# Load order, halves of the first weights, and idle transposes at the start of a decoder layer on 8 cores

### What does this kernel compute?

```python
hn = rms_norm(h, attn_norm_gain[layer])
proj = hn @ w_in[layer]                                    # 1024 -> 2304
qa, ka, va, qb, kb, vb = jnp.split(proj, SPLITS, axis=-1)  # 8 + 2 + 2 and 3 x 8 heads of 64
... # norm of q and k, partial rotary
oa, _ = banded_attention(qa, ka, va, WINDOW_A - 1, sinks)  # causal window of 128, with sinks
ob = dilated_attention(qb, kb, vb)                         # (window, dilation) (128,1) (512,4) (2048,16)
h = h + jnp.concatenate([oa, ob], axis=-1) @ w_out[layer]
hn = rms_norm(h, mlp_norm_gain[layer])
h = h + jnp.square(jax.nn.relu(hn @ w_up[layer])) @ w_down[layer]
```

### What does the change do?

Four things. The constants go behind w_in piece 5, and the masks behind the last x tile, into other buffers that are free until then (`v_b[:, 1]` and `mix[:, 1]`), with `masks` as a step of its own later; weight pieces 3, 4 and 5 are issued earlier. TensorE opens with 54 transposes of the identity in place of 30, and three groups of 12 more (`warm`) stand around the first half chunk. The second half of tile 0 is transposed behind the first half chunk, not ahead of it. Pieces 0 and 1 of w_in, which held the k columns and the v columns over the whole model dimension, hold all 256 columns over one half of the model dimension each; each is one load of 512 KB where there were two of 256 KB, and the first half chunk reads piece 0 alone.

```diff
-WARM_UP = 30
+WARM_UP, KEEP_WARM = 54, 12
...
-    steps += [("scale", 0), ("scale", 1), ("begin", 0), ("begin", 1)] + turn_x(0) + [("chunk", 0, 0)]
-    steps += [("piece", 0), ("piece", 1), ("squares", 0)] + turn_x(1) + [("chunk", 0, 1), ("squares", 1)]
+    first, rest = turn_x(0)
+    steps += [("scale", 0), ("scale", 1), ("begin", 0), ("begin", 1), first, ("warm",), ("chunk", 0, 0)]
+    steps += [("warm",), ("piece", 0), ("piece", 1), rest, ("warm",), ("squares", 0), turn_x(1)[0], ("chunk", 0, 1)]
+    steps += [turn_x(1)[1], ("squares", 1)]
...
-        if c == 4:
-            steps.append(("constants",))
...
+            g[3].append(("constants",))
             g[4].append(("x_inv", 3))
+            for k, at in enumerate((14, 16)):
+                g[at].append(("masks", k))
...
+    HALVES = FIRST, REST = slice(0, D // 2), slice(D // 2, D)
...
-        masks_raw = v_b[:].rearrange("p b t n -> p (b t n)")[:, 0:NEAR_W + a_mask.shape[1]]
+        near_raw = v_b[:, 1].rearrange("p t n -> p (t n)")[:, 0:NEAR_W]
+        a_raw = mix[:, 1, 0:a_mask.shape[1]]
...
+            n = 2 * P if w < 2 else P
+            blocks = stage[:, w % STAGES_1, cols].rearrange("p (k n) -> p k n", n=n)
+            first = KT // 2 * w if w < 2 else 0
+            k0, k1 = first + cols.start // n, first + cols.stop // n
+            return blocks, attn_gains[:, k0:k1].unsqueeze(2).to_broadcast([P, k1 - k0, n])
...
-            for cols, x_sem, w_sems in ((FIRST, x_begun, w_begun), (REST, x_landed[0], w_landed)):
-                for w in range(2):
-                    sp.dma_start(stage[:, w, cols], w_in[w][:, cols]).then_inc(w_sems[w], 16)
+            for w, (cols, x_sem) in enumerate(((FIRST, x_begun), (REST, x_landed[0]))):
+                sp.dma_start(stage[:, w, :], w_in[w]).then_inc(w_landed[w], 16)
                 sp.dma_start(x_tile(0)[:, cols], x[0][:, cols]).then_inc(x_sem, 16)
             load_x(1)
             load_x(2)
             load_w(2)
             load_x(3)
+            load_w(3)
             load_x(4)
             load_x(5)
-            load_w(3)
+            load_w(4)
+            load_x(6)
+            load_x(7)
+            load_w(5)
             for g, row in enumerate(head_gains):
                 sp.dma_start(gains[:, g, :], row.to_broadcast([P, HD])).then_inc(const_landed, 16)
             sp.dma_start(neg_sink[:], sinks.to_broadcast([P, HEADS_A])).then_inc(const_landed, 16)
-            sp.dma_start(masks_raw[:, 0:NEAR_W], near_mask).then_inc(const_landed, 16)
-            sp.dma_start(masks_raw[:, NEAR_W:], a_mask).then_inc(const_landed, 16)
-            load_x(6)
-            load_w(4)
-            load_x(7)
-            load_w(5)
             for j in range(8, TILES):
                 load_x(j)
-            sp.dma_start(own_rows[:], own_mask).then_inc(const_landed, 16)
+            sp.dma_start(near_raw, near_mask).then_inc(masks_landed, 16)
+            sp.dma_start(a_raw, a_mask).then_inc(masks_landed, 16)
+            sp.dma_start(own_rows[:], own_mask).then_inc(masks_landed, 16)
...
+            def begin_piece(half):
+                cols = HALVES[half]
+                act.wait_ge(begun_scaled, half + 1)
+                nc.scalar.activation(place(0)[0][:, cols], stage[:, 0, cols], ACT.Copy).then_inc(w_hi_begun, 1)
...
+                if w < 2:
+                    cols = HALVES[w]
+                    act.wait_ge(w_scaled, w + 1)
+                    nc.scalar.activation(place(1)[0][:, cols], stage[:, 1, cols], ACT.Copy).then_inc(w_hi_done, 1)
+                    return
...
+            def scale_begun(half):
+                dve.wait_ge(w_landed[0], 16)
                 dve.wait_ge(gain_landed, 16)
-                blocks, by = scaled(w, FIRST)
+                blocks, by = scaled(0, HALVES[half])
...
-                dve.wait_ge(const_landed, 16 * 7)
-                nc.vector.tensor_copy(near[:], masks_raw[:, 0:NEAR_W])
-                nc.vector.tensor_copy(a_rows[:], masks_raw[:, NEAR_W:])
+                dve.wait_ge(const_landed, 16 * 5)
...
+            def masks(k):
+
+                dve.wait_ge(masks_landed, 16 * 3)
+                raw_mask, rows = ((near_raw, near), (a_raw, a_rows))[k]
+                nc.vector.tensor_copy(rows[:], raw_mask).then_inc(masks_ready, 1)
...
+                if kind == "kv_a":
+                    by_half = [t_[:, slot:slot + 2, :].rearrange("p s (k n) -> p (s k) n", n=2 * P) for t_ in (w_hi, w_lo)]
...
                 for k in range(half * KT // 2, (half + 1) * KT // 2):
-                    nc.tensor.matmul(out, xT_hi[:, t, k, :], hi[:, :, k, :], start=(k == 0), stop=False)
-                    nc.tensor.matmul(out, xT_hi[:, t, k, :], lo[:, :, k, :], start=False, stop=False)
-                    ins = nc.tensor.matmul(out, xT_lo[:, t, k, :], hi[:, :, k, :], start=False, stop=(k == KT - 1))
+                    w_k = [r[:, k, :] for r in by_half] if kind == "kv_a" else [hi[:, :, k, :], lo[:, :, k, :]]
+                    nc.tensor.matmul(out, xT_hi[:, t, k, :], w_k[0], start=(k == 0), stop=False)
+                    nc.tensor.matmul(out, xT_hi[:, t, k, :], w_k[1], start=False, stop=False)
+                    ins = nc.tensor.matmul(out, xT_lo[:, t, k, :], w_k[0], start=False, stop=(k == KT - 1))
...
+            def keep_warm():
+
+                for _ in range(KEEP_WARM):
+                    nc.tensor.transpose(o_ps[:, 0, 0:P], ident[:], ident[:])
...
-    pieces = [k_a[0], v_a[0]]
+    kv_a = np.stack([r[0].reshape(P, kt, P) for r in (k_a, v_a)], axis=2).reshape(P, 2, kt * P)
+    pieces = [kv_a[:, 0], kv_a[:, 1]]
```

More of the change, by code:

```diff
@@ L339, in split_phase @@
     NEAR_W = near_mask.shape[1]
-    FIRST, REST = slice(0, D // 2), slice(D // 2, D)
+    HALVES = FIRST, REST = slice(0, D // 2), slice(D // 2, D)
     steps = schedule()
@@ L405, in split_phase @@
         consts_ready = sem("consts_ready")
+        masks_landed, masks_ready = sem("masks_landed"), sem("masks_ready")
         w_landed = [sem(f"w_landed{b}") for b in range(STAGES_1)]
         w_hi_done, w_lo_done = sem("w_hi_done"), sem("w_lo_done")
-        x_begun, w_begun = sem("x_begun"), [sem(f"w_begun{w}") for w in range(2)]
+        x_begun = sem("x_begun")
         begun_scaled, w_scaled = sem("begun_scaled"), sem("w_scaled")
@@ L472, in scaled @@
         def scaled(w, cols):
-            blocks = stage[:, w % STAGES_1, cols].rearrange("p (k n) -> p k n", n=P)
-            k0, k1 = cols.start // P, cols.stop // P
-            return blocks, attn_gains[:, k0:k1].unsqueeze(2).to_broadcast([P, k1 - k0, P])
+            n = 2 * P if w < 2 else P
[3 more added lines that the diff above has]
+            return blocks, attn_gains[:, k0:k1].unsqueeze(2).to_broadcast([P, k1 - k0, n])
         def source(w):
@@ L631, in tables @@
                 nc.scalar.preload_act_table_set("natural_log_exp_and_others")
-            def begin_piece(w):
-                act.wait_ge(begun_scaled, w + 1)
-                nc.scalar.activation(place(w)[0][:, FIRST], stage[:, w, FIRST], ACT.Copy).then_inc(w_hi_begun, 1)
+            def begin_piece(half):
+                cols = HALVES[half]
+                act.wait_ge(begun_scaled, half + 1)
+                nc.scalar.activation(place(0)[0][:, cols], stage[:, 0, cols], ACT.Copy).then_inc(w_hi_begun, 1)
             def round_piece(w):
-                cols = REST if w < 2 else slice(0, D)
+                if w < 2:
[3 more added lines that the diff above has]
+                    return
                 if freeing_chunk(w) is not None:
@@ L644, in round_piece @@
                     act.wait_ge(w_landed[w % STAGES_1], 16 * (w // STAGES_1 + 1))
-                nc.scalar.activation(place(w)[0][:, cols], stage[:, w % STAGES_1, cols], ACT.Copy).then_inc(w_hi_done, 1)
+                nc.scalar.activation(place(w)[0], stage[:, w % STAGES_1, :], ACT.Copy).then_inc(w_hi_done, 1)
             def sum_squares(j):
@@ L748, in scale_piece @@
                     return
-                pool.wait_ge(w_landed[w % STAGES_1], 16 * (w // STAGES_1 + 1))
+                piece, cols = (1, HALVES[w]) if w < 2 else (w, slice(0, D))
+                pool.wait_ge(w_landed[piece % STAGES_1], 16 * (piece // STAGES_1 + 1))
                 pool.wait_ge(gain_landed, 16)
-                blocks, by = scaled(w, REST if w < 2 else slice(0, D))
+                blocks, by = scaled(piece, cols)
                 nc.gpsimd.tensor_tensor(blocks, blocks, by, ALU.mult).then_inc(w_scaled, 1)
@@ L837, in x_step, with begin_piece @@
                 dve.wait_ge(x_link, x_links[0])
-            def scale_begun(w):
-                dve.wait_ge(w_begun[w], 16)
+            def scale_begun(half):
+                dve.wait_ge(w_landed[0], 16)
                 dve.wait_ge(gain_landed, 16)
-                blocks, by = scaled(w, FIRST)
+                blocks, by = scaled(0, HALVES[half])
                 nc.vector.tensor_tensor(blocks, blocks, by, ALU.mult).then_inc(begun_scaled, 1)
```

(19 more changed lines are left out.)

### What does the profiler show before the change?

One profiled execution on the slowest core, in us unless ns is written; L12 is line 12 of the kernel. 1 busy time (PEld: TensorE's weight loads), 2 busy tenths in 40 slices (PEclk: granted clock), 3 DMA queues, 4 the chain that ended last, 5 costly groups with the idle time before them and its releaser, 6 DMA issues. The chain is left out here.

```text
span 520.8 us, 9479 instructions; the slowest of 8 cores (515.1 to 520.8 us)
## 1 busy us (share of the span) xinstructions
PE 493.4 (95%) x3607; PEld 465.4 (89%) x3607; DVE 309.2 (59%) x608; ACT 250.4 (48%) x472; POOL 132.1 (25%) x260
## 2 busy tenths in 40 slices
PE   5959999989999899999998999999999999999996
PEld 5959898989999899989998798898899899899985
DVE  2586658586456773477857645465555555555553
ACT  3756834545336353256654443355454554544450
POOL 2122389681823706335404300000000000000000
PEclk9897999999999999999999999999999999999999
DMA  6665402120002110022220041087656666666622
GB/s 176 190 199 170 182 2 81 35 89 6 37 1 82 41 42 2 1 82 82 82 89 33 6 158 40 20 285 187 194 166 201 182 183 195 181 189 174 195 79 81
DMA packets 17468, 57.57 MB, mean 111 GB/s; under 512 B 2832, under 2 KB 2832, under 8 KB 17424
## 3 DMA queue, kind: packets, MB, share of 16 engines
q1 hardware_dynamic: 17424, 56.97, 35.9%
HBM read 55.92 MB, written 1.05 MB: 109 GB/s over the span
## 5 line engine op out<-in xcount | busy, mean ns | idle before, releaser
L1050 PE MATMUL proj_ps<-w_hi,xT_hi 128*128 128x256 f32 x456 | 134.6, 295 | 2.0 <-DVE w_lo L855 1.6
L1052 PE MATMUL proj_ps<-w_hi,xT_lo 128*128 128x256 f32 x456 | 130.1, 285 | 0.0
L1051 PE MATMUL proj_ps<-w_lo,xT_hi 128*128 128x256 f32 x456 | 130.0, 285 | 0.0
L1264 DVE TENSOR_TENSOR w_lo<-w_stage,w_hi 128x1024 fp32r<-128x1024 f32 x60 | 73.5, 1225 | 31.5 <-ACT w_hi L1241 31.5
L1050 PEld LDWEIGHTS proj_ps<-w_hi,xT_hi 128*128 128x128 f32 x456 | 88.4, 194 | 3.4 <-DVE w_lo L855 2.5
L1051 PEld LDWEIGHTS proj_ps<-w_lo,xT_hi 128*128 128x128 f32 x456 | 88.5, 194 | 0.2
L1052 PEld LDWEIGHTS proj_ps<-w_hi,xT_lo 128*128 128x128 f32 x456 | 88.3, 194 | 0.0
L1241 ACT ACTIVATE w_hi<-w_stage 128x1024 fp32r<-128x1024 f32 x60 | 63.2, 1053 | 30.4 <-PE s_ps L1313 29.3
L1162 PE MATMUL up_ps<-xT_hi,w_hi 128*128 128x256 f32 (+1 forms) x272 | 76.6, 282 | 0.5 <-PEq L344 0.3
L1164 PE MATMUL up_ps<-xT_hi,w_lo 128*128 128x256 f32 (+1 forms) x272 | 76.6, 281 | 0.0
L1163 PE MATMUL up_ps<-xT_lo,w_hi 128*128 128x256 f32 (+1 forms) x272 | 76.5, 281 | 0.0
(11 more groups left out here) (128 smaller groups left out, 914.9 us busy)
## 6 DMA issues: line engine op xcount, KB each, us to landing
w_stage<-w_up_in SPq DMA_DIRECT2D x32, 512.0 KB, 3.7
w_stage<-w_down_in SPq DMA_DIRECT2D x32, 512.0 KB, 4.4
w_stage<-w_in_in SPq DMA_DIRECT2D x16, 512.0 KB, 4.4
probs<-x_in SPq DMA_DIRECT2D x10, 512.0 KB, 7.8
w_stage<-w_out_in SPq DMA_DIRECT2D x8, 512.0 KB, 3.4
w_stage<-w_in_in SPq DMA_DIRECT2D x4, 256.0 KB, 6.5
own_rows<-x_in SPq DMA_DIRECT2D x2, 512.0 KB, 6.2
layer_out<-y SPq DMA_DIRECT2D x4, 256.0 KB, 2.3
```

The costliest lines, as they stand in the source:

```text
L1050: nc.tensor.matmul(out, xT_hi[:, t, k, :], hi[:, :, k, :], start=(k == 0), stop=False)
L1051: nc.tensor.matmul(out, xT_hi[:, t, k, :], lo[:, :, k, :], start=False, stop=False)
L1052: ins = nc.tensor.matmul(out, xT_lo[:, t, k, :], hi[:, :, k, :], start=False, stop=(k == KT - 1))
L1264: nc.vector.tensor_tensor(w_lo[:, slot, :], stage[:, k % STAGES_2, :], w_hi[:, slot, :].bitcast(F32), ALU.subtract).then_inc(w_lo_done, 1)
```

### How long did it take before?

| | |
|---|---|
| time, median of 3 runs | 523.27 us (lowest 522.56) |
| the profiled execution | 522.6 us, span of its slowest core 520.8 us |
| spans of the 8 cores | 515.1 to 520.8 us |
| granted clock of the 8 cores, mean | 0.986 to 0.992 |
| PE busy | 493.4 us, 95% of the span |
| DVE / ACT / POOL busy | 309.2 / 250.4 / 132.1 us |
| DMA | 57.57 MB, mean 111 GB/s |

### What was expected?

TensorE was taken as the bound from about 20 us, hardly ever waiting but for one hole. Regaining 8.6 us there less 1.8 us at the start gave 6.8 us: 516.5 us, 1.3% faster, likely range 512.8 to 520.2 us.

### Did it help?

The edit hardly moved the run time (-0.44%).

| | before | after |
|---|---|---|
| median of 9 runs | 523.72 us | 521.92 us |
| ratio | | 0.9956, 95% interval 0.9937 to 0.9974 |
| the profiled execution | 522.6 us, slowest span 520.8 us | 520.57 us, slowest span 518.8 us |
| mean of the 8 spans | 518.75 us | 517.16 us |
| lowest and highest span | 515.1 (core 1), 520.8 (core 2) | 516.1 (core 7), 518.8 (core 3) |

The account below looks back on a forecast made before the run.

Parts of the forecast that it names:

- nearly all of the 8.6 us back, and all of it on the path: TensorE around tile 6: wait of 6.3 us plus 2.3 us of slower matmuls, nearly all regained since TensorE binds to the end.
- The 6.3 us wait for x tile 6: TensorE between 33.7 and 40 us: tile 6's load stands behind the constants and masks; moving them removes the 6.3 us wait.
- the 2.3 us of half clock behind it: Five microseconds after the hole at clock 0.50: 24 matmuls that take 2.7 us at full speed, costing 2.3 us more.
- The start: TensorE's opening: idle transposes 3.1 us and moved half of tile 0 0.5 us, less clock gains; net 1.8 us later.
- 24 idle transposes on TensorE's path: The last two groups of 12 at the start: 3.1 us on the path at full clock, eight taking 1.04 us.
- what a full clock gives back: At the start, half clock avoided: 0.7 us on eight transposes and 1.1 us on 12 matmuls.
- the new pieces by halves of the model dimension: Pieces 0 and 1 of w_in: no bytes or matmuls moved, first scaling somewhat later; no cost in the sum.

Follow-up runs that it names:

- the first comparison: The whole change against the kernel before, median of 9 runs each: 521.92 us against 523.72 us, ratio 0.9956 (0.9937 to 0.9974).

### Why was the prediction right in its mechanism and wrong in its size?

The main cause of the measured outcome is the order of the loads: alone it takes 4.4 us off (ratio 0.9916, 0.9893 to 0.9939), and the whole change, on the same chip, 2.7 us (0.9948, 0.9929 to 0.9966). The three other parts without it take nothing off (1.0014, 1.0000 to 1.0029).

The step that failed is "nearly all of the 8.6 us back, and all of it on the path". It was worth 4.4 us, for two reasons: the first is shown; of the second it is shown that it acts, not how much of the time it takes.

- The 6.3 us wait for x tile 6 and the 2.3 us of half clock behind it were read from the slowest core and taken for the kernel's. On that core the forecast came near: with the load order alone it read its first q chunk 8.0 us sooner. But the wait was uneven: 4.2 to 7.9 us with a lower clock behind it on five cores, which ended at 518.9 to 520.8 us, and 1.1 to 2.5 us without it on three, which ended at 515.1 to 517.7. The time is that of the slowest core, and a core that hardly had the hole was only 5.7 us ahead of the one that had it. On the mean of the executions on one chip the load order alone brought the slowest core from 521.7 to 517.4 us and the fastest from 515.0 to 514.4. The new slowest core of the profiled execution was late from the start: 3.2 us behind at its first chunk, 1.8 of them from its first x tiles and 1.4 from a held VectorE step, and still 3.0 us behind at the end.
- Part was given back. Pieces that land sooner are scaled sooner by GpSimd, and its 1.90 us instruction then falls on VectorE's small steps, which stand still until it ends: one of 0.16 us took 1.69. TensorE waited up to 2.0 us for `v_a` on some cores, and about 1 us on most for the split of tile 6. The core that was 8.0 us ahead was 6.5 ahead at its next q chunk and 5.4 at its end; 1.0 of the rest went between 74 and 80 us, where TensorE waits 0.9 us for GpSimd's norm. The Trainium skill has the rule, in "SBUF — State Buffer", section "SBUF: two separate sides": of all engines only VectorE and GpSimd contend for a pair of SBUF ports, and whoever starts first has it for the whole instruction while the other is held; on VectorE's side this concerns operations with two SBUF inputs (if GpSimd's operation reads SBUF) or in a two-port mode. The traces agree (1.69 us for 0.16), and with four instructions in place of one each of three small steps took about 0.5 us. The prediction treated an earlier load as free.

How much of the time the hold is worth isn't settled. Within one execution of the whole change the cores that waited 1.6 to 2.0 us for `v_a` ended at 517.0 to 518.4 us and the others at 515.6 to 516.1. But with the scaling made to wait for `x_inv`, which brought that wait to 0.3 us on every core, the ratio, 0.9951 (0.9932 to 0.9969), can't be told from the whole change's 0.9956 and 0.9948.

The start was forecast to cost 1.8 us and cost 1.7 on top of the load order, or 0.7 without it. That 1.8 and 1.7 agree is luck: the reason isn't borne out. The cost was put down to 24 idle transposes on TensorE's path, less what a full clock gives back. Without any of them, and with 30 opening transposes, the ratio was 0.995 (0.9927 to 0.9973), as with them: they raise the granted clock from 0.77 and 0.55 to 1.00 (2.4 GHz) between 10 and 20 us and, within about 1 us, give back what they take. Transposing tiles 0 and 1 whole again removed a wait of 1.07 us for VectorE and put one of 1.2 to 1.6 us for a load in its place on five cores (ratio 0.9974, 0.9953 to 0.9995). But each of these two parts can hide what the other costs, and they were not taken out together; nor were the new pieces by halves of the model dimension, whose cost the sum put at nothing, tried by themselves. So which of the start's parts costs the 1.7 us stays open.

In the sum: 8.6 - 1.8 = 6.8 us was forecast; 4.4 - 1.7 = 2.7 us came on that chip, 2.3 us in the first comparison. The range of 512.8 to 520.2 us left the term of 8.6 us no room to be a half.

### What carries over to other kernels?

A wait read from the slowest of several cores is worth no more than that core's distance to one that hardly has the wait: look at the same wait, and at the spans, on every core before it enters a sum. A load that lands earlier starts the engine behind it earlier, so look at what that engine then runs beside, here GpSimd beside VectorE's short steps on TensorE's path. A granted clock of 1.00 is no gain by itself; here the kernel with the fuller clock was the slower one.

### What did the runs show that was not expected?

- The length of a VectorE step of two numbers a partition was set by GpSimd: 0.16 us alone, 1.69 us under one instruction of 1.90 us, 0.48 to 0.54 us under four of a quarter's size. A split of an x tile that reads PSUM took its usual 0.69 us at 18.67 us, while GpSimd scaled piece 2 (17.20 to 19.10 us).
- In the profiled executions the load order alone ran at a mean granted clock of 0.990 to 0.993 and ended its cores at 515.9 us on the mean; the whole change ran at 0.997 to 1.000 and ended them at 517.2 us.
